# A four-layer block in split float32: gate and up by token, the first norm on transposed rows, and the last unit by token tile

## Chip, core, metric

One core of one Trainium2 chip runs the whole program. The metric is the device time of one execution in microseconds (us), the median of three runs.

## What is computed

The program is two pairs of layers on 256 tokens of width 1024: a gated delta rule mixer and a block attention mixer, then two layers with attention and a feed-forward part each. Everything is float32. The change touches the first norm, the two feed-forward parts and the end:

```python
def rms_norm(x, g):
    xf = x.astype(jnp.float32)
    y = xf * lax.rsqrt(jnp.mean(xf * xf, axis=-1, keepdims=True) + EPS)
    return (y * g.astype(jnp.float32)).astype(x.dtype)
...
# first layer: x + gated_deltanet_mixer(rms_norm(x, a_norm_g[i]), a_w_in[i], ...)
# feed-forward of layers l0 and l1: h = rms_norm(x, ffn_norm)
#   x = x + (silu(h @ w_gate) * (h @ w_up)) @ w_down      w_gate, w_up: 1024 x 2816, w_down: 2816 x 1024
```

## The kernel before

Every large product is done on TensorE in three passes. A float32 weight piece is read by DMA into one of four slots of `raw`; ScalarE copies it to `whi` in the type fp32r (`hi`, line 629), VectorE writes what the copy lost to `wlo` (`lo`, line 1118), and the same is done with the activations (`xh`, `xl`). `three` (lines 1803 to 1807) issues high times high, high times low and low times high into the same PSUM tile. `whi` and `wlo` have two slots each. One **unit** is 4 blocks of 128 rows by 512 columns of a weight (1 MB); the 136 units (a few are smaller) are one numbered list, and counters carry the order: `lo_done` (two per unit, from VectorE), `unit_used` (one per unit, from TensorE), `acc_read["D"]` and `acc_read["A"]` (a PSUM accumulator has been read). Each engine's program is written out by hand, in the order in which it runs; no scheduler moves anything.

Two shapes of product exist. `fm` (feature by token) makes the weight block the stationary operand and streams 256 tokens: 12 matmuls of 256 columns for each 128 rows of the weight. `tm` (token by feature) makes the activation block stationary and streams 512 weight columns: 6 matmuls of 512 columns for the same work.

In a feed-forward part, `gate_up` makes FC = 11 **chunks** of two units: 256 columns of gate and 256 of up side by side. For each chunk TensorE runs `fm` (96 matmuls). The result has features on partitions, tokens along the row. VectorE multiplies gate by the spread row factor `rbc` (line 1657), ScalarE applies silu (line 1009), VectorE multiplies by up (line 1666) and splits the result into `hTh` and `hTl` (lines 1671, 1673), which the down projection uses as stationary operands. `rbc` holds 1/rms of each token along the row, alike on all partitions: `spread` (lines 1906 to 1913) makes it with two small products against the identity. Ten of the eleven chunks are in a hardware loop of five turns.

The first norm squares x on ScalarE, takes the root on VectorE by an integer guess and three Newton steps, scales the rows of x into `xn` on both engines, and then TensorE transposes the eight column blocks of both token tiles (16 transposes) into PSUM; ScalarE (`gained`) and VectorE (`lost`) split them with the gain. At the end, `lowered` adds the down projection to x, 512 columns at a time, and SyncE writes these 512 columns of both token tiles with one DMA.

Of the kernel before, what the change touches and what calls it, by code (L numbers as in the profile page):

```python
# [94 lines left out]
def block_kernel(nc, A, out):  # L95
    ctx = ExitStack()
    with ctx:
# [319 lines left out]
        SPREAD_BANK = dict(nb=5, nc=7, nf0=4, nf1=4)  # L417
# [4 lines left out]
        share("look", ("lat", "mqk"), mean=[1] * 2, y=[1] * 2)  # L422
        share("spread", ("nb", "nc", "nf0", "nf1"), rbc=[1] * 4)
        share("attn", ("b", "m", "f"), sc=(8, 8, 16), max=(16, 16, 32), exp=(16, 16, 32), p=(16, 16, 32),
              pT=(8, 8, 24), pTs=(8, 8, 24), pv=(8, 8, 16), out_hi=(2, 4, 8), out=(2, 4, 8), out_sb=(8, 4, 8))
        share("ff", ("ff0", "ff1"), scaled=(FC, FC), gate=(FC, FC), hi=(FC, FC), lo=(FC, FC), down=(1, 1))

        def step(name, what):
            return S(shared[name, what])
# [38 lines left out]
        def _(sp):  # L468
# [59 lines left out]
            for n in range(NT):  # L528
                sp.wait_ge(S("final_x"), n + 1)
                sp.dma_start(out[0, :, 512 * n:512 * (n + 1)].rearrange("(t p) d -> p t d", p=P),  # L530
                             x[:, :, 512 * n:512 * (n + 1)]).then_inc(S("out_done"), 16)
            sp.wait_ge(S("out_done"), 16 * NT)
# [3 lines left out]
        def _(pool):  # L536
# [10 lines left out]
            pool.wait_ge(*past("na", "T", 4))  # L547
# [66 lines left out]
        def _(act):  # L614
# [36 lines left out]
            def first_norm():  # L651

                ms, y, _ = rms["na"]
                for tt in range(NT):
                    act.wait_ge(S(f"x_in{tt}"), 16)
                    nc.scalar.activation(xn[:, tt, :], x[:, tt, :], ACT.Square,
                                         accum_out=ms[:, tt:tt + 1]).then_inc(step("na", "ss"), 1)
                hi(0, parts=(0,))
                act.wait_ge(*past("na", "root", 1))
                for a in (slice(0, 512), slice(512, D)):  # L660
                    nc.scalar.activation(xn[:, 1, a], x[:, 1, a], ACT.Copy, scale=y[:, 1:2]).then_inc(S("xn1"), 1)
                hi(0, parts=(1,))
                emitted[0] = 1
                act.wait_ge(S("cols_done"), 1)
                gained("na", 0, gain_a, xh, range(4))
# [337 lines left out]
            def feed_forward(n):  # L1003
                b, gs = U_GU[n], ffn[n][2]

                def gate(c, i=None):

                    act.wait_ge(*past(f"ff{n}", "scaled", c + 1 if i is None else i * 2 + (c + 1)))
                    nc.scalar.activation(gs[:, c % 2, :], gs[:, c % 2, :], ACT.Silu).then_inc(step(f"ff{n}", "gate"), 1)

                nc.scalar.preload_act_table(ACT.Silu)
                hi_until(b + 4)
# [6 lines left out]
                emitted[0] += 4 * (FC // 2)  # L1019

            between("nf0", gain_f0, xh, U_CO, 4, J_CO, U_GU[0], rows=True)
            feed_forward(0)
# [79 lines left out]
            feed_forward(1)  # L1102
# [4 lines left out]
        def _(dve):  # L1107
# [65 lines left out]
            def first_norm():  # L1173

                ms, y, _ = rms["na"]
                dve.wait_ge(*past("na", "ss", NT))
                root("na", ms, D)
                half_norm = lambda a: nc.vector.tensor_scalar(xn[:, 0, a], x[:, 0, a], y[:, 0:1], None, ALU.mult).then_inc(S("xn0"), 1)
                half_norm(slice(0, 512))
# [4 lines left out]
                emitted[0] = 1  # L1184
                lost("na", 0, gain_a, xh, xl, range(2, KT))
# [41 lines left out]
            dve.wait_ge(S("rows_T"), 1)  # L1227
            nc.vector.tensor_copy(cols[:, 0, 0:N_ROWS0], ps[:, 0, 0:N_ROWS0]).then_inc(S("cols_done"), 1)
# [420 lines left out]
            def feed_forward(n, name):  # L1649
                b, j = U_GU[n], J_GU[n]  # L1650
                hTh, hTl, gs, hid = ffn[n]
                d0 = read_by("D", j - 1)

                def gate(c, i=None):

                    dve.wait_ge(unit_used, b + 2 * c + 2 if i is None else i * 4 + (b + 2 * c + 2))
                    nc.vector.tensor_tensor(gs[:, c % 2, :].rearrange("p (m t) -> p m t", m=2),  # L1657
                                            ps[:, bank(j + c), :].rearrange("p (m t) -> p m t", m=2),
                                            rbc[:].unsqueeze(1).to_broadcast([P, 2, T]), ALU.mult)\
                        .then_inc(step(f"ff{n}", "scaled"), 1)  # L1660

                def hidden(c, i=None):

                    at_ = (lambda k: k) if i is None else (lambda k: i * 2 + k)
                    dve.wait_ge(*past(f"ff{n}", "gate", at_(c + 1)))
                    nc.vector.tensor_tensor(hid[:, c % 2, :], gs[:, c % 2, :], ps[:, bank(j + c) + 1, :], ALU.mult)\
                        .then_inc(acc_read["D"], 1)
                    dve.wait_ge(acc_read["D"], at_(d0 + c + 1))
                    k = slice(2 * c, 2 * c + 2) if i is None else bass.ds(i * 4 + 2 * c, 2)
                    src = hid[:, c % 2, :].rearrange("p (a t) -> p a t", a=2)  # L1670
                    nc.vector.tensor_copy(hTh[:, k, :], src).then_inc(step(f"ff{n}", "hi"), 1)
                    dve.wait_ge(*past(f"ff{n}", "hi", at_(c + 1)))
                    nc.vector.tensor_tensor(hTl[:, k, :], src, hTh[:, k, :].bitcast(F32), ALU.subtract)\
                        .then_inc(step(f"ff{n}", "lo"), 1)

                rstd(name)
                lo_until(b + 3)
                spread(name)
                gate(0)
# [8 lines left out]
                emitted[0] += 4 * (FC // 2)  # L1688

            def lowered(n, name):  # L1690
# [3 lines left out]
                def residual(c):  # L1694
                    if c:
                        dve.wait_ge(unit_used, U_DN[n] + FT // 2)
                    else:
                        dve.wait_ge(*past(f"ff{n}", "down", 1))
                    for tt in range(NT):
                        xs = x[:, tt, 512 * c:512 * c + 512]  # L1700
                        last = nc.vector.scalar_tensor_tensor(xs, ps[:, bank(j + c) + tt, :], y[:, tt:tt + 1], xs,
                                                              ALU.mult, ALU.add)
                    last.then_inc(S("final_x") if n else acc_read["D"], 1)
# [90 lines left out]
        def _(pe):  # L1794
# [14 lines left out]
            def tm(g, j, h_, l_, width=512, each=None, between=None, inside=None, after=None):  # L1809

                acc_free(j)
                for half in range(2):
                    if half and between:
                        between()
                    pe.wait_ge(lo_done, 2 * (g + half) + 1)
                    wh = whi[:, (g + half) % HIGH, 0:4 * width].rearrange("p (k n) -> p k n", k=4)
                    wl = wlo[:, (g + half) % LOW, 0:4 * width].rearrange("p (k n) -> p k n", k=4)
                    for k4 in range(4):
                        k = 4 * half + k4
                        if k4 == 2:  # L1820
                            pe.wait_ge(lo_done, 2 * (g + half) + 2)
# [93 lines left out]
            pe.wait_ge(S("const_in"), 32)  # L1915
            pe.wait_ge(S("rows_in"), 16 * 5)
            nc.tensor.transpose(ps[:, 0, 0:N_ROWS0], rows[0:N_ROWS0, 0, :], ident[0:N_ROWS0, 0:N_ROWS0]).then_inc(S("rows_T"), 1)
            pe.wait_ge(S("cols_done"), 1)
# [380 lines left out]
            def feed_forward(n, name, j_before, after=None):  # L2299
                b, j = U_GU[n], J_GU[n]  # L2300
                hTh, hTl, _, _ = ffn[n]
                fm(b, j, xh, xl, each=name, inside=lambda: turn_x(name, 1, x, j_before))
                spread(name)
# [8 lines left out]
                for u in range(FT // 2):  # L2312
# [6 lines left out]
                    for k4 in range(4):  # L2319
                        c, k = down_c(u, k4), down_k(u, k4)  # L2320
# [104 lines left out]
```

## Time and profile before

| What | us |
|---|---|
| median of 3 runs | 986.53 |
| lowest, highest | 986.35, 986.79 |
| the profiled execution, device time | 988.05 |
| its span in the trace | 986.3 |
| TensorE busy | 955.6 |
| VectorE busy | 636.7 |
| ScalarE busy | 484.2 |

The span is what the trace covers from the first instruction to the last event; device time adds what lies around it, 1.75 us for the profiled execution. Matmul ends are modelled, so the pace of TensorE is read from the distance between starts, not from one instruction's length.

### The profile page before, as it was taken

The page shows a single profiled execution, that of the slowest core. Times are in us where ns is not written, and L with a number is a line of the kernel's source. Part 1 is how long each engine was busy: PE and PEld are TensorE (multiplying, and loading weights), DVE is VectorE, ACT ScalarE, POOL GpSimd, SP SyncE. Part 2 cuts the span into 40 slices and gives each one's busy share as a digit, 9 for nine tenths or more (in the row PEclk, how much of TensorE's full clock was granted, in tenths as well). Part 3 has the DMA queues.
Part 4 walks back from the last instruction along what each step waited for, and adds up shares of the span by engine and source line. Part 5 has one row for each costly group of instructions (what it writes and reads, how often), then busy time and mean ns, then how long its engine had stood idle before and what let it go on. Part 6 is the DMA issues. An engine that isn't in the chain of part 4 may idle for free.

```text
span 986.3 us, 16045 instructions
## 1 busy us (share of the span) xinstructions
PE 955.6 (97%) x6292; PEld 851.5 (86%) x6292; DVE 636.7 (65%) x1091; ACT 484.2 (49%) x818; POOL 32.9 (3%) x43
## 2 busy tenths in 40 slices
PE   5999999999999999899999999999999999999998
PEld 5999999789989888668999998888766699999886
DVE  5786967765565688687665664566666575566543
ACT  5368432463565566556433443554656463343341
POOL 2001000000000012100000000010000000000000
PEclk9999989999999999999999999999999999999999
DMA  9434321346434455223555655555332255565550
GB/s 332 155 131 139 119 75 45 124 155 234 149 129 161 143 160 174 83 86 120 178 173 172 196 185 174 188 160 179 126 117 86 86 172 171 183 198 172 176 186 22
DMA packets 106280, 148.27 MB, mean 150 GB/s; under 512 B 12548, under 2 KB 59328, under 8 KB 106096
## 3 DMA queue, kind: packets, MB, share of 16 engines
q1 hardware_dynamic: 101998, 145.34, 45.9%
q0 software_dynamic: 704, 1.77, 0.5%
q10 hardware_dynamic: 3522, 0.39, 0.3%
q8 instruction: 38, 0.62, 0.3%
q14 instruction: 18, 0.15, 0.0%
HBM read 146.03 MB, written 1.45 MB: 150 GB/s over the span
## 4 chain that ended last, share of the span: by engine, by line
PE 88%; DVE 6%; ACT 3%; issue 1%; DMA 1%; SPq 0%; DVEq 0%; ACTq 0%
PE ps L1805 24%; PE ps L1806 24%; PE ps L1807 24%; PE ps L1895 4%; DVE wlo L1118 2%; PE ps L2014 1%; PE ps L2389 1%; ACT whi L629 1%; PE ps L2362 1%; PE ps L1931 1%; PE ps L2020 1%; DMA raw<-in_a_w_in 1%; PE ps L2388 1%; PE ps L2168 1%; DVE G L1264 0%
## 5 line engine op out<-in xcount | busy, mean ns | idle before, releaser
L629 ACT ACTIVATE whi<-raw 128x1024 fp32r<-128x1024 f32 (+1 forms) x272 | 271.0, 1044 | 304.9 <-PE ps L1807 302.4
L1118 DVE TENSOR_TENSOR wlo<-raw,whi 128x1024 fp32r<-128x1024 f32 (+1 forms) x272 | 319.4, 1215 | 144.7 <-ACT whi L629 144.4
L1805 PE MATMUL ps<-xh,whi 128*128 128x256 f32 x1088 | 312.0, 287 | 1.6 <-DVE wlo L1118 1.6
L1806 PE MATMUL ps<-xl,whi 128*128 128x256 f32 x1088 | 308.8, 284 | 0.0
L1807 PE MATMUL ps<-xh,wlo 128*128 128x256 f32 x1088 | 308.7, 284 | 0.0
L1805 PEld LDWEIGHTS ps<-xh,whi 128*128 128x128 f32 x1088 | 209.7, 193 | 2.6 <-issue 1.9
L1806 PEld LDWEIGHTS ps<-xl,whi 128*128 128x128 f32 x1088 | 209.8, 193 | 0.1
L1807 PEld LDWEIGHTS ps<-xh,wlo 128*128 128x128 f32 x1088 | 209.7, 193 | 0.0
L1805 PE MATMUL ps<-whi,xh 128*128 128x512 f32 (+1 forms) x192 | 79.0, 412 | 0.9 <-DVE wlo L1118 0.5
L1807 PE MATMUL ps<-whi,xl 128*128 128x512 f32 (+1 forms) x192 | 74.6, 389 | 0.0
L1806 PE MATMUL ps<-wlo,xh 128*128 128x512 f32 (+1 forms) x192 | 74.5, 388 | 0.0
L1805 PE MATMUL ps<-whi,hTh 128*128 128x512 f32 x176 | 69.6, 395 | 0.0
L1806 PE MATMUL ps<-wlo,hTh 128*128 128x512 f32 x176 | 69.5, 395 | 0.0
L1807 PE MATMUL ps<-whi,hTl 128*128 128x512 f32 x176 | 69.5, 395 | 0.0
L1805 PE MATMUL ps<-whi,zh 128*128 128x512 f32 x128 | 54.8, 428 | 1.7 <-DVE zl L1726 1.4
L1806 PE MATMUL ps<-wlo,zh 128*128 128x512 f32 x128 | 50.5, 395 | 0.0
L1807 PE MATMUL ps<-whi,zl 128*128 128x512 f32 x128 | 50.5, 395 | 0.0
L1805 PEld LDWEIGHTS ps<-whi,xh 128*128 128x128 f32 x192 | 36.1, 188 | 10.5 <-issue 3.9
L1657 DVE TENSOR_TENSOR gate_s<-ps,rbc 128x512 f32<-128x512 f32 x22 | 15.2, 692 | 46.2 <-PE ps L1807 46.2
L1807 PEld LDWEIGHTS ps<-whi,xl 128*128 128x128 f32 x192 | 36.0, 188 | 7.3
L1806 PEld LDWEIGHTS ps<-wlo,xh 128*128 128x128 f32 x192 | 36.2, 189 | 5.2
L1807 PEld LDWEIGHTS ps<-whi,hTl 128*128 128x128 f32 x176 | 33.0, 187 | 8.1
(385 smaller groups left out, 1240.6 us busy)
## 6 DMA issues: line engine op xcount, KB each, us to landing
raw<-in_l_w_gate SPq DMA_DIRECT2D x44, 512.0 KB, 3.9
raw<-in_l_w_up SPq DMA_DIRECT2D x44, 512.0 KB, 4.9
raw<-in_l_w_down SPq DMA_DIRECT2D x44, 512.0 KB, 4.6
raw<-in_l_w_in SPq DMA_DIRECT2D x36, 512.0 KB, 4.5
raw<-in_a_w_in SPq DMA_DIRECT2D x32, 512.0 KB, 4.6
raw<-in_w_kv SPq DMA_DIRECT2D x16, 512.0 KB, 4.8
raw<-in_b_w_in SPq DMA_DIRECT2D x16, 512.0 KB, 4.3
raw<-in_l_w_o SPq DMA_DIRECT2D x16, 512.0 KB, 4.4
```

What stands on the lines that cost most here:

```text
L629: nc.scalar.activation(whi[:, g % HIGH, a], raw[:, g % RAW, a], ACT.Copy).then_inc(hi_done, 1)
L1118: nc.vector.tensor_tensor(wlo[:, g % LOW, a], raw[:, g % RAW, a], whi[:, g % HIGH, a].bitcast(F32), ALU.subtract).then_inc(lo_done, 1)
L1657: nc.vector.tensor_tensor(gs[:, c % 2, :].rearrange("p (m t) -> p m t", m=2), ps[:, bank(j + c), :].rearrange("p (m t) -> p m t", m=2), rb ...
L1805: mm(o_, a_h, b_h, start=start, stop=False, skip_group_check=True)
L1806: mm(o_, a_h, b_l, start=False, stop=False, skip_group_check=True)
L1807: return mm(o_, a_l, b_h, start=False, stop=stop, skip_group_check=True)
L1895: last = nc.tensor.transpose(ps[:, b, P * n:P * n + P], s, ident)
L1931: last = mm(ps[:, b, k:k + 1], G[:, t, 256 * h + P * tt:256 * h + P * tt + P], C[:, ONES:ONES + 1], start=True, stop=True)
L2014: last = mm(ps[:, 4 + q_, P * n:P * n + P], G[:, 8, a], Y[:, a], start=True, stop=True)
L2020: last = mm(ps[:, 4 + q_, P * n:P * n + P], G[:, 10, a], G[:, 4, a], start=True, stop=True)
L2168: last = mm(o_, b_qT[:, h, P * tt:P * tt + P], b_kT[:, h, 0:keys], start=True, stop=True)
L2362: mm(ps[r, 7, 0:T], v(0), f_pT[:, h % 2, 0:T], start=True, stop=False, skip_group_check=True)
```

## The change

There are three edits.

1. In both feed-forward parts a chunk's gate and up are made with `tm`: tokens on partitions, the 512 columns (256 gate, 256 up) along the row. The row factor is then one number per partition, and ScalarE applies it inside silu, straight from PSUM, one activation for each token tile (`gate`); `rbc` and its `spread` are gone there. VectorE multiplies by up (`hidden`). The product must still be feature by token for the down projection, so TensorE transposes it, four 128 by 128 blocks for each chunk (`turn_hidden`), between the two units of the next chunk; for the last chunk before the second unit of the down projection. ScalarE then copies the transposed PSUM tile to `hTh` (`hidden_high`), and VectorE subtracts (`hidden_low`).
2. The first norm transposes raw x as soon as it is in. The root now comes from ScalarE (Ln and Exp) and one Newton step; the factor is spread (two products and a copy), and VectorE multiplies each of the eight transposed blocks by gain and factor into `xnT` (`scaled`), which ScalarE copies to `xh` and VectorE splits (`low`). Unit 1's split is moved in between these.
3. In the last unit of the last down projection the four blocks are run for token tile 0 and then for token tile 1; VectorE adds and SyncE writes each tile's last 512 columns by itself.

```diff
-        SPREAD_BANK = dict(nb=5, nc=7, nf0=4, nf1=4)
+        SPREAD_BANK = dict(na=3, nb=5, nc=7)
+        TURN_BANK = (6, 7)
...
+            for tt in range(NT):
+                sp.wait_ge(S("final_x"), tt + 2)
+                sp.dma_start(out[0, P * tt:P * tt + P, 512:D], x[:, tt, 512:D]).then_inc(S("out_done"), 16)
...
 # ScalarE, feed-forward
+                    act.wait_ge(unit_used, b + 2 * c + 2 if i is None else i * 4 + (b + 2 * c + 2))
+                    for tt in range(NT):
+                        last = nc.scalar.activation(gs[:, c % 2, 256 * tt:256 * tt + 256], ps[:, bank(j + c) + tt, 0:256],
+                                                    ACT.Silu, scale=r[:, tt:tt + 1])
...
                         hi(b + 2 * c + 2, i=i)
+                        hidden_high(c - 1, i)
                         hi(b + 2 * c + 3, i=i)
                         gate(c, i)
...
 # VectorE, first norm
+                mean("na", rms["na"][0], D)
+                refine("na")
+                dve.wait_ge(S("rows_T"), 1)
+                nc.vector.tensor_copy(cols[:, 0, 0:N_ROWS0], ps[:, 0, 0:N_ROWS0]).then_inc(S("cols_done"), 1)
+                spread("na")
+                dve.wait_ge(S("cols_done"), 1)
+                scaled(range(2))
                 lo(0, parts=(0,))
-                half_norm(slice(512, D))
-                lost("na", 0, gain_a, xh, xl, range(2))
+                low(range(2))
+                scaled(range(2, 4))
                 lo(0, parts=(1,))
-                emitted[0] = 1
-                lost("na", 0, gain_a, xh, xl, range(2, KT))
+                low(range(2, 4))
+                scaled((4, 5))
+                low((4, 5))
+                lo(1, parts=(0,))
+                scaled((6, 7))
+                low((6, 7))
+                lo(1, parts=(1,))
...
 # VectorE, feed-forward
                     for c in (1, 2):
                         lo(b + 2 * c + 2, i=i)
-                        gate(c, i)
+                        hidden_low(c - 1, i)
                         lo(b + 2 * c + 3, i=i)
                         hidden(c, i)
...
 # TensorE
-            for c in range(2):
-                pe.wait_ge(S("xn0"), c + 1)
-                pe.wait_ge(S("xn1"), c + 1)
-                turn_x("na", c, xn, None)
...
-                        fm(b + 2 * c, j + c, xh, xl, i=i, free=False)
+                        tm(b + 2 * c, j + c, xh, xl, i=i, between=lambda: turn_hidden(c - 1, i))
...
+                    tts = [(0, 1)]
+                    if n and u == FT // 2 - 1:
+                        tts = [(0,), (1,)]
+                    for part in tts:
```

TensorE, gate/up loop, where one chunk passes from its first unit to its second (`hid` is the product of silu(gate) and up, `C` the identity). Before, in the loop's first rows:

```order
L1805 MATMUL ps<-xh,whi 128x256
L1806 MATMUL ps<-xl,whi 128x256
L1807 MATMUL ps<-xh,wlo 128x256
L1805 MATMUL ps<-xh,whi 128x256
L1806 MATMUL ps<-xl,whi 128x256
```

After, in the middle of a chunk:

```order
L1845 MATMUL ps<-whi,xh 128x512
L1846 MATMUL ps<-wlo,xh 128x512
L1847 MATMUL ps<-whi,xl 128x512
L2349 REGISTER_ALU
L1937 MATMUL ps<-C,hid 128x128 x4
L1857 REGISTER_ALU
L1845 MATMUL ps<-whi,xh 128x512
L1846 MATMUL ps<-wlo,xh 128x512
```

The matmuls are of 512 columns in place of 256, half as many, and four transposes stand in between. VectorE at the start of the program, before, from the first scaled half row on (`st` holds the root, `cols` the gains):

```order
L1178 TENSOR_SCALAR xn<-x,st 128x512 [waits root_root]
L1118 TENSOR_TENSOR wlo<-raw,whi 128x1024 [waits hi_done]
L1178 TENSOR_SCALAR xn<-x,st 128x512
L1169 SCALAR_TENSOR_TENSOR xl<-ps,cols,xh 128x256 [waits norm_hi] x2
L1118 TENSOR_TENSOR wlo<-raw,whi 128x1024 [waits hi_done]
L1169 SCALAR_TENSOR_TENSOR xl<-ps,cols,xh 128x256 [waits norm_hi] x6
L1118 TENSOR_TENSOR wlo<-raw,whi 128x1024 [waits hi_done] x2
L1305 TENSOR_TENSOR wab_l<-wab,wab_h 128x128 [waits wab_hi]
```

VectorE at the same place after, from the copy of the spread factor on:

```order
L1253 COPY rbc<-ps 128x256 [waits spread_rbc]
L1203 SCALAR_TENSOR_TENSOR xn<-ps,cols,rbc 128x256 [waits norm_T,cols_done,dve_chain]
L1203 SCALAR_TENSOR_TENSOR xn<-ps,cols,rbc 128x256 [waits norm_T]
L1143 TENSOR_TENSOR wlo<-raw,whi 128x1024 [waits hi_done]
L1209 TENSOR_TENSOR xl<-xn,xh 128x256 [waits norm_hi] x2
L1203 SCALAR_TENSOR_TENSOR xn<-ps,cols,rbc 128x256 [waits norm_T] x2
L1143 TENSOR_TENSOR wlo<-raw,whi 128x1024 [waits hi_done]
L1209 TENSOR_TENSOR xl<-xn,xh 128x256 [waits norm_hi] x2
L1203 SCALAR_TENSOR_TENSOR xn<-ps,cols,rbc 128x256 [waits norm_T] x2
L1209 TENSOR_TENSOR xl<-xn,xh 128x256 [waits norm_hi] x2
L1143 TENSOR_TENSOR wlo<-raw,whi 128x1024 [waits hi_done]
```

Each transposed block now takes two VectorE instructions in place of one, and all four splits of weight units 0 and 1 stand among them (two more rows of `xn` and `xl` follow before the fourth).

## Rows read from the trace of the kernel before

**Rows 1.** The page: the span, and the busy time of TensorE (share, instructions).

```profile
span 986.3 us, 16045 instructions
...
PE 955.6 (97%) x6292; PEld 851.5 (86%) x6292; DVE 636.7 (65%) x1091; ACT 484.2 (49%) x818; POOL 32.9 (3%) x43
```

**Rows 2.** Timeline, ScalarE, gate/up (start us, us, what, xcount [idle <-releaser]).

```profile
496.62 2.01 ACT L629 ACTIVATE whi<-raw 128x1024 fp32r<-128x1024 f32 x2 [3.75 <-PE ps L1807]
...
502.38 2.01 ACT L629 ACTIVATE whi<-raw 128x1024 fp32r<-128x1024 f32 x2 [3.23 <-PE ps L1807]
```

**Rows 3.** Timeline, ScalarE, down projection of layer 0.

```profile
594.44 2.01 ACT L629 ACTIVATE whi<-raw 128x1024 fp32r<-128x1024 f32 x2 [3.13 <-PE ps L1807]
...
600.04 2.01 ACT L629 ACTIVATE whi<-raw 128x1024 fp32r<-128x1024 f32 x2 [3.59 <-PE ps L1807]
```

**Rows 4.** Timeline, TensorE, four transposes between matmuls of 512 columns.

```profile
681.26 0.39 PE L1807 MATMUL ps<-whi,xl 128*128 128x512 f32 x1
681.49 0.60 PE L1895 MATMUL ps<-C,f_qk 128*128 128x128 f32 x4
681.84 0.48 PE L1805 MATMUL ps<-whi,xh 128*128 128x512 f32 x1
682.16 0.39 PE L1806 MATMUL ps<-wlo,xh 128*128 128x512 f32 x1
```

**Rows 5.** Timeline, TensorE, the spread of the row factor in gate/up.

```profile
472.83 0.28 PE L1807 MATMUL ps<-xh,wlo 128*128 128x256 f32 x1
...
473.51 0.28 PE L1806 MATMUL ps<-xl,whi 128*128 128x256 f32 x1
```

**Rows 6.** Timeline and groups by form: gate/up after a chunk; a PSUM read.

```profile
497.71 2.36 DVE L1118 TENSOR_TENSOR wlo<-raw,whi 128x1024 fp32r<-128x1024 f32 x2 [0.40 <-ACT whi L629]
...
499.99 0.68 DVE L1666 TENSOR_TENSOR hid<-gate_s,ps 128x512 f32<-128x512 f32 x1
...
L715 ACT ACTIVATE G<-ps,cols 128x256 f32<-128x256 f32 x24 | 9.3, 471 | 0.0
```

**Rows 7.** Timeline, all engines, the first norm.

```profile
6.74 0.46 PE L1917 MATMUL ps<-C,G 121*128 121x121 f32 x1 [6.74 <-DMA C<-in_consts]
...
7.50 0.17 DVE L1137 TENSOR_SCALAR st<-st 128x2 f32<-128x2 f32 x1
...
11.62 3.65 PE L1895 MATMUL ps<-C,xn 128*128 128x128 f32 x16 [4.42 <-ACT xn L661]
...
14.92 0.56 PE L1805 MATMUL ps<-xh,whi 128*128 128x256 f32 x1
...
15.71 2.43 DVE L1169 SCALAR_TENSOR_TENSOR xl<-ps,cols,xh 128x256 fp32r<-128x256 f32 x6
```

**Rows 8.** Timeline, TensorE, first chunk: its pace changes; the 16-column product.

```profile
17.20 0.41 PE L1806 MATMUL ps<-xl,whi 128*128 128x256 f32 x1
17.41 0.32 PE L1807 MATMUL ps<-xh,wlo 128*128 128x256 f32 x1
17.57 0.28 PE L1805 MATMUL ps<-xh,whi 128*128 128x256 f32 x1
...
24.75 0.28 PE L1805 MATMUL ps<-xh,wab_h 128*16 128x256 f32 x1
```

**Rows 9.** By line (ns min/median/max) and by form: steps like the new.

```profile
L648 ACT ACTIVATE st<-st x2: 206/210/214, 361.2 to 391.0; 128x4 f32<-128x4 f32 x1, 128x32 f32<-128x32 f32 x1
...
L1726 DVE TENSOR_TENSOR zl<-f_o,zh 128x256 fp32r<-128x256 f32 x8 | 3.4, 419 | 3.5 <-ACT zh L1093 3.5
...
L1207 DVE COPY rbc<-ps x4: 406/416/425, 229.0 to 804.9; 128x256 f32<-128x256 f32 x4
```

**Rows 10.** Timeline and DMA queue (packets, MB, share), 975 to 987 us.

```profile
981.68 1.41 DVE L1701 SCALAR_TENSOR_TENSOR x<-ps,st,x 128x512 f32<-128x512 f32 x2 [7.62 <-PE ps L1807]
...
983.12 0.38 SPq L530 DMA_DIRECT2D out<-x  x1
...
q1 hardware_dynamic: 272, 0.52, 11.6%
```

More of the change, by code:

```diff
@@ L1651, in feed_forward @@
                 hTh, hTl, gs, hid = ffn[n]
[L1652 to L1660, printed above, removed]
@@ L1670, in hidden @@
[L1670 to L1674, printed above, removed]
+                    dve.wait_ge(step(f"ff{n}", "gate"), at_(past(f"ff{n}", "gate", c + 1)[1]))
@@ L1676, in feed_forward @@
                 rstd(name)
-                lo_until(b + 3)
-                spread(name)
-                gate(0)
                 lo_until(b + 4)
@@ L1694, in residual @@
                 def residual(c):
-                    if c:
+                    if c and not n:
                         dve.wait_ge(unit_used, U_DN[n] + FT // 2)
-                    else:
+                    elif not c:
                         dve.wait_ge(*past(f"ff{n}", "down", 1))
                     for tt in range(NT):
+                        if c and n:
+                            dve.wait_ge(*past(f"ff{n}", "down", 2)) if tt == 0 else dve.wait_ge(unit_used, U_DN[n] + FT // 2)
                         xs = x[:, tt, 512 * c:512 * c + 512]
@@ L1702, in residual @@
                                                               ALU.mult, ALU.add)
-                    last.then_inc(S("final_x") if n else acc_read["D"], 1)
+                        if c and n:
+                            last.then_inc(S("final_x"), 1)
+                    if not (c and n):
+                        last.then_inc(S("final_x") if n else acc_read["D"], 1)
                 return residual
@@ L1807, in three, with tm @@
                 return mm(o_, a_l, b_h, start=False, stop=stop, skip_group_check=True)
-            def tm(g, j, h_, l_, width=512, each=None, between=None, inside=None, after=None):
-                acc_free(j)
+            def tm(g, j, h_, l_, width=512, each=None, between=None, inside=None, after=None, i=None):
+                low = lambda n: n if i is None else i * 8 + n
+                if i is None:
+                    acc_free(j)
                 for half in range(2):
@@ L1814, in tm @@
                         between()
-                    pe.wait_ge(lo_done, 2 * (g + half) + 1)
+                    pe.wait_ge(lo_done, low(2 * (g + half) + 1))
                     wh = whi[:, (g + half) % HIGH, 0:4 * width].rearrange("p (k n) -> p k n", k=4)
@@ L1820, in tm @@
                         if k4 == 2:
-                            pe.wait_ge(lo_done, 2 * (g + half) + 2)
+                            pe.wait_ge(lo_done, low(2 * (g + half) + 2))
                         if k == 2 and inside:
@@ L2300, in feed_forward, with turn_hidden @@
                 b, j = U_GU[n], J_GU[n]
-                hTh, hTl, _, _ = ffn[n]
-                fm(b, j, xh, xl, each=name, inside=lambda: turn_x(name, 1, x, j_before))
-                spread(name)
+                hTh, hTl, _, hid = ffn[n]
+                def turn_hidden(c, i=None):
+                    d_ = read_by("D", J_GU[n] + c)
+                    pe.wait_ge(acc_read["D"], d_ if i is None else i * 2 + d_)
+                    turn(step(f"ff{n}", "turned"), TURN_BANK[c % 2],
+                         [hid[:, c % 2, T * tt + P * f:T * tt + P * f + P] for f in range(2) for tt in range(NT)])
+                tm(b, j, xh, xl, each=name, inside=lambda: turn_x(name, 1, x, j_before))
                 with pe.Fori(0, FC // 2) as i:
```

119 lines of the change are left out of this document (74 added, 45 removed).

## Prediction

> **What bounds the kernel now.** I read the page first: TensorE is busy for 955.6 of the 986.3 us of the span, VectorE for 636.7 and ScalarE for 484.2 [rows 1]. So time comes off only where TensorE's stream gets shorter, or at the two ends, where it waits or is done. Busy time does not price a matmul here, since each one's drawn end lies inside the next, so I then read the timeline for the distance between starts. In gate/up ScalarE starts a split each time TensorE finishes a unit; two of these starts lie 5.76 us apart [rows 2], which is 48 matmuls of 256 columns at 0.120 us. In the down projection, which already streams 512 columns, they lie 5.60 us apart [rows 3]: 24 matmuls at 0.2333 us. In both it is ScalarE that waits, over 3 us of each unit, and for TensorE; TensorE's starts show no gap. Last I read the ends. TensorE has constants at 6.74 but starts its 16 transposes at 11.62, after a wait of 4.42 for the scaled rows, and its first real matmul at 14.92 [rows 7]. At the end VectorE begins at 981.68 with two additions, and the last write is issued at 983.12 [rows 10].
>
> **The products of gate and up.** A chunk is two units. It goes from 2 x 5.76 = 11.52 us to 2 x 5.60 = 11.20 us: the same multiplications in half as many matmuls, each with twice the columns. That is 0.32 us a chunk; for 22 chunks (11 in each of two layers) -7.0 us. I take the down projection's pace, since it has the same two operand roles, the same type and the same 512 columns.
>
> The Trainium skill (TensorE: Matmul & The Clock Gate, section Back-to-back issue gap) puts the isolated gap at N/2.4 plus about 2.5 ns, which would be 109.2 ns for 256 columns and 215.8 ns for 512; by it the edit would save only 0.12 us a chunk, or 2.7 us in all. The rows differ from it (120 and 233.3 ns), and the measurement decides.
>
> **The transposes.** Each chunk gains four transposes. The trace has just this group inside a stream of 512-column matmuls: last matmul at 681.26, four transposes from 681.49, the next matmul at 681.84 and its follower at 682.16 [rows 4]. From the first to the last is 0.90 us, where two paces would be 0.467; so a group costs 0.43 us, including the longer step behind it. TensorE runs in order, so nothing hides it: 22 x 0.43 = +9.5 us. The saving does not pay for them: a chunk is 0.11 us longer, 11.63 for 11.52.
>
> **The spreads.** Two products against the identity went between matmuls at 472.83 and 473.51 [rows 5]: 0.68 us where two paces are 0.24. Both layers lose them: -0.9 us.
>
> Sum of the feed-forward edits: -7.0 + 9.5 - 0.9 = +1.6 us.
>
> **What hides the rest of them.** ScalarE and VectorE get other work, which costs nothing while it is early enough. Take a chunk's end as zero. ScalarE splits the next unit for 2.01 us [rows 2] and then does two silus of 128x256 from PSUM, each at most the 0.47 us of the scaled PSUM read [rows 6]: done by 3.0. VectorE starts its 2.36 us of `lo` at 1.09 (497.71 against 496.62) and then multiplies for 0.68 [rows 2, 6]: done at 4.2. The transposes are due at 5.60. So `hidden` is 1.4 us early. Behind it, `hidden_high` waits for the transposes, but ScalarE first has 2.01 us of split to do; it is free for them at 2.0 after the chunk's middle, needs at most 0.94 (twice the 0.47 of half the width), and VectorE, busy with `lo` until 3.5, subtracts by 4.3. The next splits wait for TensorE until 5.6, so nothing queued behind these waits is late. If this cover went, each 0.1 us of lateness would cost 20 x 0.1 = 2 us.
>
> **The start.** TensorE can transpose raw x from 6.74. Before, 16 transposes went from 11.62 to 14.9 [rows 7], 0.2 us each; so they are done near 10.0, the gain rows' transpose and the spread products follow (3 to 5 more at 0.2), until about 11.2. The root is earlier: mean at 7.50 [rows 7], two lookups of 0.21 [rows 9] and three short steps give 8.8. VectorE copies the factor (0.42 [rows 9]) and is ready at 11.75. From there it is VectorE that sets the pace. Its steps are 8 `scaled` at 0.39 us (six like them take 2.43 with the last one's drain [rows 7]), 8 `low` of at most 0.42 [rows 9] and 4 halves of `lo` at 1.18 [rows 6]. The first matmul needs two `scaled`, one `lo`, one `low`: 11.75 + 0.8 + 1.2 + 0.4 = 14.1, which is 0.8 us before 14.92. But all twenty steps are 3.1 + 3.2 + 4.7 = 11.0 us, some 1.3 of waits for ScalarE's copies come on top (unit 1's second half is split on ScalarE only behind the copies of the last two blocks), so `lo` of unit 1 ends near 24.0, and `wab_l`, queued behind it, near 24.2. The 16-column product that needs it stood at 24.75 before [rows 8]. So TensorE, however early it starts, gets at most 0.5 us here. What else it needs: block 4 waits for the first half of unit 1, at 20.5. Its own pace adds to that. Before, matmuls came every 0.21 us up to 17.4 and every 0.12 from 17.57 [rows 8]; TensorE had been issuing without a pause since 11.62. Now it stops near 11.2 and resumes at 14.1. If it speeds up at the same time as before, it ends the sixth block at 24.3 (-0.4); if it needs three microseconds more, at 25.5 (+0.8). I take -0.2, near the former. The two paces are nearly one to two, like TensorE's two clock levels of 1.2 and 2.4 GHz; no row tells when the level will change after the new pause, so both cases stay in the range.
>
> **The end.** The last unit has the same 24 matmuls, in another order. Tile 0's addition and write happen under tile 1's 2.8 us. Behind the last matmul stand one addition in place of two, -0.70 us (half of 1.41), and a write of half the size: the last 0.52 MB take 11.6% of the 12 us window, 1.4 us [rows 10], so half is -0.7. The write's size may count for less, since its fixed part stays; bounds -0.7 and -1.4, and I take -1.4, as the DMA share is proportional to bytes.
>
> **Sum.** +1.6 - 0.2 - 1.4 = 0.0 us on a span of 986.3, in an execution of 988.05; the median of the runs is 986.53, and the sum is carried over to it: 986.5. What a measurement of this kernel can tell from no change is about 0.2%, 2.0 us.
>
> **Rivals.**
> - *The products are late for their transposes* (slower). It decides once `hidden` slips by more than the 1.4 us above. For it: silu with a per-partition factor on PSUM does not occur in the trace, and it is two instructions for one. Against it: the nearest row is 0.47 us, and it would need 1.2 us each. With 0.3 us of lateness in 20 chunks: +6, 992.5. Chance 0.04.
> - *512-column matmuls save less in this loop* (slower). If gate/up streams at a fixed small surplus over the columns, the saving is 2.7 instead of 7.0 us: 990.8. Against it: rows 3 show 5.60 over whole units of like work. Chance 0.03. This is the page's gap rule.
> - *TensorE resumes slowly and stays slow longer, and the write gains nothing*: +1.0 and +0.7 on the sum, 988.2 to 988.6. For it: the pause of 3 us. Chance 0.10, half of it past the 2 us bound.
> - *The transposes cost less* (faster). If the follower's longer step (0.08) vanished and the group cost 0.33, it would give 22 x 0.10 = 2.2 us back: 984.3. Against it: the eight groups of four in the trace show the same step. Chance 0.07.
> - *The forecast*, all hidden and only the sum: 0.76, own range 985.2 to 988.0.
>
> **Chances.** Faster: 0.07 and 0.02 of the forecast's lower edge, 0.09. Slower: 0.04 + 0.03 + 0.05, 0.12. Same: 0.79. The range is 984.9 to 988.3; it holds the bounds of the start (-0.5 to +0.8) and of the end, and leaves out the two slow rivals and most of the fast one.
>
> **What would show it.** Splits of ScalarE in the gate/up loop alternate 5.60 and 6.03 us apart, 11.63 for a chunk, with no wait before the transposes. First real matmul near 14.1, the 16-column product near 24.4. The last write 0.75 us behind the last matmul, and the span's end 1.4 us nearer to it. I am wrong if a chunk is not 11.6 us, if TensorE waits for `hid`, or if the first chunk ends a microsecond off.

## The result, and the profile after

The changed kernel takes 982.88 us (median of 16 runs), the kernel before 987.99 us in the same session (16 runs): a ratio of 0.9957 [0.9946, 0.9968], so it is faster, by 0.3 to 0.5%. The ratio divides the means (983.67 by 987.89 us, 4.2 us apart, where the medians are 5.1 apart); one run of the 16, 1574.22 us at a granted clock of 0.56, is a slow one and is left out, as is one of 1901.35 us of d64 below. The forecast was no change, 986.5 us with a range from 984.9. The page of the kernel after:

```profile
span 981.0 us, 14099 instructions
...
PE 953.2 (97%) x5320; PEld 806.2 (82%) x5320; DVE 611.0 (62%) x1045; ACT 498.6 (51%) x862; POOL 32.9 (3%) x43
```

Against [rows 1] the span is 5.3 us shorter, and TensorE is still busy for 97% of it. Its timeline on ScalarE in the gate/up loop answers to [rows 2]:

```profile
484.52 2.01 ACT L632 ACTIVATE whi<-raw 128x1024 fp32r<-128x1024 f32 x2 [3.42 <-PE ps L1847]
486.43 0.82 ACT L1021 ACTIVATE gate_s<-ps,st 128x256 f32<-128x256 f32 x2
489.96 2.01 ACT L632 ACTIVATE whi<-raw 128x1024 fp32r<-128x1024 f32 x2 [2.71 <-PE ps L1847]
491.87 0.58 ACT L1030 ACTIVATE hTh<-ps 128x512 f32 x1
495.87 2.01 ACT L632 ACTIVATE whi<-raw 128x1024 fp32r<-128x1024 f32 x2 [3.42 <-PE ps L1847]
```

Read the distances between the splits: 5.44 us for the unit without transposes and 5.91 with them. A chunk is 11.35 us where the prediction had 11.63 and the kernel before 11.52, so the saving does pay for the transposes. The down projection has not moved: 5.60 us a unit, as in [rows 3].

```profile
598.38 2.01 ACT L632 ACTIVATE whi<-raw 128x1024 fp32r<-128x1024 f32 x2 [3.15 <-PE ps L1847]
603.98 2.01 ACT L632 ACTIVATE whi<-raw 128x1024 fp32r<-128x1024 f32 x2 [3.59 <-PE ps L1847]
```

So one kernel streams 512-column matmuls at two paces: 24 in 5.44 us (0.2267 us each) in gate/up, 24 in 5.60 us (0.2333) in the down projection. TensorE's rows around the transposes, as in [rows 4]:

```profile
489.31 0.39 PE L1846 MATMUL ps<-wlo,xh 128*128 128x512 f32 x1
489.53 0.39 PE L1847 MATMUL ps<-whi,xl 128*128 128x512 f32 x1
489.76 0.60 PE L1937 MATMUL ps<-C,hid 128*128 128x128 f32 x4
490.12 0.48 PE L1845 MATMUL ps<-whi,xh 128*128 128x512 f32 x1
490.43 0.39 PE L1846 MATMUL ps<-wlo,xh 128*128 128x512 f32 x1
490.66 0.40 PE L1847 MATMUL ps<-whi,xl 128*128 128x512 f32 x1
```

From 489.53 to 490.43 are 0.90 us, as before. The next steps are 0.23 instead of 0.227, so the unit as a whole pays 5.91 - 5.44 = 0.47 us. No row of TensorE in the loop waits for `hid`. VectorE's rows show why:

```profile
485.61 2.36 DVE L1143 TENSOR_TENSOR wlo<-raw,whi 128x1024 fp32r<-128x1024 f32 x2 [2.95 <-ACT whi L632]
487.89 0.68 DVE L1701 TENSOR_TENSOR hid<-gate_s,ps 128x512 f32<-128x512 f32 x1
491.05 2.36 DVE L1143 TENSOR_TENSOR wlo<-raw,whi 128x1024 fp32r<-128x1024 f32 x2 [2.48 <-ACT whi L632]
493.33 0.68 DVE L1710 TENSOR_TENSOR hTl<-ps,hTh 128x512 f32 x1
```

`hid` is done at 488.57, 1.19 us ahead of the transposes at 489.76. The start, all engines, for [rows 7] and [rows 8]:

```profile
7.12 3.67 PE L1937 MATMUL ps<-C,x 128*128 128x128 f32 x16 [7.12 <-DMA C<-in_consts]
...
11.43 0.42 DVE L1253 COPY rbc<-ps 128x256 f32<-128x256 f32 x1
...
14.38 0.55 PE L1845 MATMUL ps<-xh,whi 128*128 128x256 f32 x1 [2.99 <-DVE xl L1209]
...
17.29 0.41 PE L1846 MATMUL ps<-xl,whi 128*128 128x256 f32 x1
17.50 0.32 PE L1847 MATMUL ps<-xh,wlo 128*128 128x256 f32 x1
17.66 0.28 PE L1845 MATMUL ps<-xh,whi 128*128 128x256 f32 x1
...
24.49 0.28 PE L1845 MATMUL ps<-xh,wab_h 128*16 128x256 f32 x1
```

The first matmul is 0.54 us earlier than the 14.92 of [rows 7], the 16-column product 0.26 us earlier than in [rows 8]. At the end, all engines (answering to [rows 10]):

```profile
977.40 0.39 PE L1847 MATMUL ps<-whi,hTl 128*128 128x512 f32 x1
977.82 0.75 DVE L1738 SCALAR_TENSOR_TENSOR x<-ps,st,x 128x512 f32<-128x512 f32 x1 [2.04 <-PE ps L1847]
978.60 0.34 SPq L534 DMA_DIRECT2D out<-x  x1
```

From the last write's issue to the end of the span are 2.4 us, where it was 986.3 - 983.12 = 3.2. From the last matmul's start (981.25 before, 977.40 after) to the end it was 5.05 us and is 3.60.

The waits of TensorE (engine, line, what it waited for: us, times, longest) are nearly the same list in both kernels; the first norm's 4.4 us for `xn` (before) have become 3.0 us for `xl`:

```profile
PE ps L1845 <- DVE wlo L1143: 5.0, 5, 1.7
PE ps L1845 <- DVE xl L1209: 3.0, 1, 3.0
PE ps L2261 <- DVE c_buf L1663: 2.0, 1, 2.0
```

**Where the 5.3 us of the two traces come from.** Steps of the feed-forward loops: products -14.1 (22 chunks of 11.52 - 10.88 us), transposes +10.3 (22 x 0.47), spreads -0.9, together -4.7; read between the splits on both sides of the two feed-forward parts it is -2.3 and -2.2, so -4.5. Start -0.3 (the distance between the two kernels' rows from the 16-column product to 122 us), and -0.3 more between 122 and 174 us, where the two kernels run the same instructions. End -1.45. That is -6.55. In the third stage after gives 1.2 us back: `ch` to `m_qkT` takes 50.54 us for 49.33. There TensorE went on at half pace after a wait. The kernel after:

```profile
399.49 0.89 PE L2261 MATMUL ps<-c_buf,C 128*128 128x256 f32 x2 [2.02 <-DVE c_buf L1663]
400.17 0.64 PE L2262 MATMUL ps<-c_buf,C 128*128 128x128 f32 x2
400.60 0.63 PE L2263 MATMUL ps<-c_buf,C 128*128 128x128 f32 x2
```

and the kernel before:

```profile
400.10 0.70 PE L2218 MATMUL ps<-c_buf,C 128*128 128x256 f32 x2 [2.04 <-DVE c_buf L1619]
400.63 0.38 PE L2219 MATMUL ps<-c_buf,C 128*128 128x128 f32 x2
400.85 0.39 PE L2220 MATMUL ps<-c_buf,C 128*128 128x128 f32 x2
```

Two transposes come in 0.43 us and in 0.22, behind waits of the same length. The granted clock says the same: over 400 to 405 us it is 0.67 in after and 1.00 in before, part of the stretch at 1.2 GHz for 2.4. The change did not bring it: p2 and p3 below, which have nothing of the feed-forward edits, show it, and a1, which has all of the change, does not. It is one reason that runs of one kernel lie 3 to 5 us apart, and that stages are compared in traces here and totals only as ratios of many runs.

### The profile page after: what moved, and what is told of

Read it like the earlier page. It is cut to its first block, busy times and chain, and to the rows that moved or that the text cites. A ratio compares the mean times of both kernels' runs of the same rounds, so it can differ in the third digit from the quotient of the medians.

```text
span 981.0 us, 14099 instructions
## 1 busy us (share of the span) xinstructions
PE 953.2 (97%) x5320; PEld 806.2 (82%) x5320; DVE 611.0 (62%) x1045; ACT 498.6 (51%) x862; POOL 32.9 (3%) x43
## 3 DMA queue, kind: packets, MB, share of 16 engines
HBM read 146.03 MB, written 1.45 MB: 150 GB/s over the span
## 4 chain that ended last, share of the span: by engine, by line
PE 89%; DVE 7%; ACT 3%; issue 1%; DMA 1%; SPq 0%; ACTq 0%; DVEq 0%
PE ps L1845 24%; PE ps L1847 24%; PE ps L1846 24%; PE ps L1937 5%; DVE wlo L1143 2%; PE ps L2057 1%; PE ps L2444 1%; ACT whi L632 1%; PE ps L2417 1%; PE ps L1974 1%; PE ps L2063 1%; PE ps L2443 1%; PE ps L2211 1%; DMA C<-in_consts 1%; DVE G L1308 0%
## 5 line engine op out<-in xcount | busy, mean ns | idle before, releaser
L1845 PE MATMUL ps<-whi,xh 128*128 128x512 f32 (+1 forms) x544 | 218.0, 401 | 0.9 <-DVE wlo L1143 0.5
L1847 PE MATMUL ps<-whi,xl 128*128 128x512 f32 (+1 forms) x544 | 211.9, 390 | 0.0
L1846 PE MATMUL ps<-wlo,xh 128*128 128x512 f32 (+1 forms) x544 | 211.5, 389 | 0.0
L1846 PEld LDWEIGHTS ps<-wlo,xh 128*128 128x128 f32 x544 | 102.4, 188 | 18.4
L1845 PE MATMUL ps<-xh,whi 128*128 128x256 f32 x384 | 112.4, 293 | 4.6 <-DVE xl L1209 3.0
L1846 PE MATMUL ps<-xl,whi 128*128 128x256 f32 x384 | 109.7, 286 | 0.0
L1847 PE MATMUL ps<-xh,wlo 128*128 128x256 f32 x384 | 109.6, 286 | 0.0
L1845 PEld LDWEIGHTS ps<-xh,whi 128*128 128x128 f32 x384 | 74.6, 194 | 5.6 <-issue 5.0
L1846 PEld LDWEIGHTS ps<-xl,whi 128*128 128x128 f32 x384 | 74.7, 195 | 0.1
L1847 PEld LDWEIGHTS ps<-xh,wlo 128*128 128x128 f32 x384 | 74.7, 195 | 0.0
```

Of the source, the lines that this page charges most:

```text
L1845: mm(o_, a_h, b_h, start=start, stop=False, skip_group_check=True)
L1846: mm(o_, a_h, b_l, start=False, stop=False, skip_group_check=True)
L1847: return mm(o_, a_l, b_h, start=False, stop=stop, skip_group_check=True)
```

## The experiments

Only the pace of the products is off by more than 1 us: -14.1 for -7.0. The prediction took it from rows of `hTh` (0.2333). But the kernel before already had 512-column matmuls at the other pace, with `xh` as the held operand (the second name; the streamed one stands first), in the first product of layer 1:

```profile
651.04 0.39 PE L1805 MATMUL ps<-whi,xh 128*128 128x512 f32 x1
...
653.53 0.39 PE L1807 MATMUL ps<-whi,xl 128*128 128x512 f32 x1
```

**One part alone.** p1 is the feed-forward edits without the start and the end, p2 the first norm alone, p3 the last unit alone.

```diff
 # p1, against after
-                    if n and u == FT // 2 - 1:
+                    if False:
...
 # p2, against before
+                scaled(range(2))
                 lo(0, parts=(0,))
-                half_norm(slice(512, D))
-                lost("na", 0, gain_a, xh, xl, range(2))
+                low(range(2))
...
 # p3, against before
+                    if n and u == FT // 2 - 1:
+                        tts = [(0,), (1,)]
```

> The kernel before with the feed-forward edit alone (token by feature products and the transposes), first norm and end as before. From the two traces (the stretch from the first gate/up matmul to the end of each layer's down projection) I expect -4.5 us, of the changed kernel's -5.3 us in the span; the prediction's own step had +1.6. A rival, that start and end carry the gain and this edit none, would give 0 to +1.6.

Measured: 983.29 us, 0.9947 [0.9930, 0.9965].

> The kernel before with the first norm's edit alone. Prediction's step: -0.2 us (-0.5 to +0.8). The trace of the changed kernel had its first product 0.54 us and the 16-column product 0.26 us earlier, 0.6 us from the 65th us on. I expect -0.3 to -0.6 in the trace, within 0.2% in time. Rival: the pause of TensorE between transposes and products makes it stay at the slow pace longer, +0.8.

Measured: 988.77 us, 1.0008 [0.9996, 1.0020].

> The kernel before with the last unit by token tile and the split last write alone. From the last matmul's start to the span's end 3.6 us in place of 5.05, so -1.45 us; the last matmul itself where it was. Rival: a write of half the size costs as much as a whole one, -0.7.

Measured: 987.45 us, 0.9989 [0.9978, 1.0000]; last matmul 982.57, span 986.2, so 3.63 us behind it for 5.05. The feed-forward edits hold the gain: p1 alone is as fast as all three within its interval. The start is nothing that the total can tell, the end about 1 us.

The traces suggest why the start gives nothing, though no run isolates it. In the four profiles with the old first norm (before, p1, a3, p3) TensorE goes from transposes straight into products and leaves the slow pace at 14.9 to 17.7 us without falling back in the first chunk. In the fourteen with the new one it waits for about 3 us in between and then has steps of 0.21 us until 17.1 to 20.2, in a1, its repetition, r4, d128 and d256 until 19.5 or later. TensorE in p3 (old start) and in a1 (new start), where the pace changes:

```profile
14.69 0.36 PE L1811 MATMUL ps<-xh,whi 128*128 128x256 f32 x1
14.89 0.28 PE L1812 MATMUL ps<-xl,whi 128*128 128x256 f32 x1
```

```profile
19.71 0.32 PE L1847 MATMUL ps<-xl,whi 128*128 128x256 f32 x1
19.88 0.29 PE L1848 MATMUL ps<-xh,wlo 128*128 128x256 f32 x1
```

The 16-column product comes at 23.4 to 24.8 us with the old start and at 24.0 to 25.8 with the new.

**The later tiles 32 bytes on.** a1 is after, a3 is before, each with one pad behind `posi`; a1 was run a second time.

```diff
+        sb("pad", [P, 8])
```

> The changed kernel with 32 unused bytes per partition ahead of the activation tiles zh, zl, hTh and hTl (and all that is allocated behind them), which moves their start from 32 past a multiple of 64 bytes to a multiple of 64, where xh and xl already lie. Theory A (the place of the stationary tile sets the pace): matmuls of 512 columns with hTh, hTl, zh, zl stationary go from 0.2333 to 0.2267 us; 528 in the two down projections and 384 with zh give 912 x 0.0067 = 6.1 us less than the changed kernel, near 976.8 in device time. Theory B (the pace belongs to the stage, by what else runs in it): no change of pace, time that of the changed kernel, 982.9.

Measured: 979.06 us, 0.9910 [0.9891, 0.9930]. `hTh`'s pace went from 0.2333 to 0.2268 and `zh`'s from 0.2333 to 0.2278; `xh`'s stayed at 0.2275. ScalarE in the down projection of a1, for [rows 3]:

```profile
602.51 2.01 ACT L633 ACTIVATE whi<-raw 128x1024 fp32r<-128x1024 f32 x2 [3.04 <-PE ps L1848]
607.95 2.01 ACT L633 ACTIVATE whi<-raw 128x1024 fp32r<-128x1024 f32 x2 [3.43 <-PE ps L1848]
```

5.44 us for 5.60. By the paces it should gain (515 + 158) x 0.0065 = 4.4 us on after, and 982.88 - 979.06 is 3.8. The expected 6.1 counted all 912 matmuls; the 4.4 counts those that stand in unbroken series.

> The kernel before with the same 32 bytes of padding. Theory A: the same 912 matmuls are faster by 0.0067 us, -6.1 us, near 980.4 where the kernel before has 986.5. Theory B: no change.

Measured: 982.08 us, 0.9937 [0.9916, 0.9957]. The unchanged kernel gains as much from 32 unused bytes as from the whole change: `hTh`'s pace is 0.2268 here too. What the tile is used for did not change, so it is not what made these matmuls slow.

> The padded kernel a1_align64 once more, beside the three others on the same chip, as their yardstick: 979 as before, 0.2268 us with hTh and 0.2272 us with xh stationary.

Measured: 978.44 us, 0.9909 [0.9892, 0.9925].

**`xh` and `xl` 32 bytes on, and the weights instead.** The second pad of a2 puts what follows at the same distance from the weights as `xh`, 32 bytes. a4 is a1 with `whi` and `wlo` moved instead; since a further pad behind them moves `x` and all later tiles by 64, the distance is 32 there too, at another place.

```diff
+        sb("pad0", [P, 8])
         xh = sb("xh", [P, KT, T], F32R)
         xl = sb("xl", [P, KT, T], F32R)
+        sb("pad1", [P, 8])
```

> The changed kernel with xh and xl moved by 32 bytes, so that they start 32 past a multiple of 64; all else stays on its side of the 64. Theory A: the matmuls of 512 columns with xh or xl stationary, some 1,584, go from 0.2267 to 0.2333 us: +10.6 us, near 993.4, and a gate/up chunk from 11.35 to 11.67 us. Theory B: 982.9 and 11.35 us.

Measured: 989.53 us, 1.0009 [0.9995, 1.0022]. ScalarE in gate/up of a2:

```profile
485.67 2.01 ACT L634 ACTIVATE whi<-raw 128x1024 fp32r<-128x1024 f32 x2 [3.54 <-PE ps L1849]
491.27 2.01 ACT L634 ACTIVATE whi<-raw 128x1024 fp32r<-128x1024 f32 x2 [2.87 <-PE ps L1849]
497.31 2.01 ACT L634 ACTIVATE whi<-raw 128x1024 fp32r<-128x1024 f32 x2 [3.54 <-PE ps L1849]
```

5.60 and 6.04 us, a chunk of 11.64: this is the prediction's chunk (5.60, 6.03, 11.63), and the gain is gone. The other 256-column stages showed something new: streaming `xh` at this offset goes at 0.1181 us a matmul for 0.1206. TensorE in a2 and in after, at the same place:

```profile
59.74 0.28 PE L1849 MATMUL ps<-xh,wlo 128*128 128x256 f32 x1
...
60.44 0.28 PE L1849 MATMUL ps<-xh,wlo 128*128 128x256 f32 x1
```

```profile
59.74 0.28 PE L1845 MATMUL ps<-xh,whi 128*128 128x256 f32 x1
...
60.46 0.28 PE L1845 MATMUL ps<-xh,whi 128*128 128x256 f32 x1
```

Six steps in 0.70 and in 0.72 us. The offset that costs a 512-column matmul 6 ns gives a 256-column one back 2 ns.

> The padded kernel a1_align64 with whi and wlo moved by 32 bytes (all other tiles keep their side of the 64). They are the streamed operand of the 512-column matmuls and the stationary one of the 256-column ones. If a stationary tile 32 past the 64 costs 0.0067 us in any role and size, the 1,152 to 1,344 matmuls of 256 columns go from 0.120 to 0.127 us, +8 to +9 us. If a streamed tile there is faster by 0.002 us, as the 256-column matmuls with xh streamed were in a2_xh_off32 (0.118 for 0.120), the 2,544 of 512 columns give -5 us. Together about +4 us over a1_align64. Rival, that only activation tiles matter: no change, 979.

Measured: 990.21 us, 1.0013 [1.0000, 1.0026]; paces 0.2332, 0.2333 and 0.1180, as in a2.

**The transposes.** t1 does one transpose a chunk in place of four; three quarters of what `hTh` gets are then stale, so it leaves out part of the product.

```diff
-                         [hid[:, c % 2, T * tt + P * f:T * tt + P * f + P] for f in range(2) for tt in range(NT)])
+                         [hid[:, c % 2, T * tt + P * f:T * tt + P * f + P] for f in range(1) for tt in range(1)])
```

> The changed kernel with one transpose a chunk in place of four; three quarters of the transposed product are left out, so it computes something else. The price of the transposes: if each costs 0.108 us and the group has no fixed part, 22 x 3 x 0.108 = -7.1 us and a step from one unit to the next of 5.44 + 0.15 us; if the group has a fixed part of 0.1 us or more, -5 us and 5.44 + 0.2 or more.

Measured: 975.47 us, 0.9872 [0.9852, 0.9891]. ScalarE in gate/up of t1:

```profile
484.39 2.01 ACT L632 ACTIVATE whi<-raw 128x1024 fp32r<-128x1024 f32 x2 [3.08 <-PE ps L1847]
489.83 2.01 ACT L632 ACTIVATE whi<-raw 128x1024 fp32r<-128x1024 f32 x2 [2.71 <-PE ps L1847]
495.40 2.01 ACT L632 ACTIVATE whi<-raw 128x1024 fp32r<-128x1024 f32 x2 [3.08 <-PE ps L1847]
```

5.44 and 5.57 us: one transpose costs 0.13 us, four 0.47. So there is no fixed part worth naming, and 66 fewer save 66 x 0.113 = 7.5 us, which is 982.88 - 975.47 = 7.4.

**Distance or place, and how far apart.** r1 is a1 with everything from `whi` on moved by 32 bytes alike. r2 moves `xh` by 16 bytes, and d64, d128, d256 move `xh` and `xl` alone by 64, 128 and 256; in r2 the longer tiles also brought `xl` to 80 bytes and `zh` and `hTh` to 128. (`o` is 16, 32 or 64 floats.)

```diff
 # r1
+        sb("pad2", [P, 8])
         whi = sb("whi", [P, HIGH, UNIT], F32R)
...
 # d64, d128, d256
+        xh, xl = (sb(n, [P, KT * T + 64], F32R)[:, o:KT * T + o].rearrange("p (k t) -> p k t", k=KT) for n in ("xh", "xl"))
```

> The padded kernel a1_align64 with whi, wlo and every tile behind them moved by 32 bytes, so that streamed and stationary tiles are again alike, but all 32 past a multiple of 64. If the pace depends on whether the two operands' starts differ (relative theory): 512-column matmuls 0.2267 us and 256-column ones 0.120 us, as in a1_align64, time near 979. If it depends on the multiple of 64 itself (absolute theory): 0.2333 and 0.118, time near 990 as with only the weights moved.

Measured: 978.84 us, 0.9918 [0.9897, 0.9938], all paces those of a1. With a2 and a4, which have one distance at two places and one pace, this shows that it is the distance between the two tiles' starts, not the place of either.

> The padded kernel a1_align64 with xh and xl 16 bytes past a multiple of 64 and all else on a multiple. If only the 32-byte halves count: the gate/up pace stays 0.2267 us, time 979. If any difference counts: 0.2333 us or more for the 1,584 matmuls with xh stationary, +10.6 us, near 989.

Measured: 989.98 us, 1.0029 [1.0012, 1.0046].

> The padded kernel a1_align64 with xh and xl moved by 64 bytes against whi and wlo; all other tiles keep a multiple of 256 bytes. Period 64: 0.2272 us with xh stationary, as in a1_align64. Period 128 or 256: slower, up to 0.2333 us (+10 us over a1_align64).

Measured: 986.72 us, 0.9971 [0.9953, 0.9988].

> As d64_xh, by 128 bytes. Period 64 or 128: 0.2272 us. Period 256: slower, up to 0.2333 us; r2's hTh and zh, 128 bytes off, had 0.2324 and 0.2332.

Measured: 985.09 us, 0.9980 [0.9960, 0.9999].

> As d64_xh, by 256 bytes. Each of the three periods gives 0.2272 us and the time of a1_align64, near 979; a longer period would give up to 0.2333 us.

Measured: 980.62 us, 0.9924 [0.9897, 0.9950]. Over a1 the three are +7.7, +6.0 and +1.6 us. The first two are under the expected +10, which left out that streaming `xh` gets faster; the ratios of d256 and a1 overlap.

The paces by the distance between the starts of the held or streamed tile and of the weights, modulo 256 bytes (us between starts; `xh`, and `hTh` where it differs):

| distance | 512 columns, `xh` held | 512 columns, `hTh` held | 256 columns, `xh` streamed |
|---|---|---|---|
| 0 (before, after, a1, a3, r1, p1) | 0.2272 to 0.2279 | 0.2267 to 0.2270 (a1, a3, r1, d64, d128, d256) | 0.1201 to 0.1206 |
| 16, `xl` 80 (r2) | 0.2333 | | 0.1191 |
| 32 (a2, a4) | 0.2332, 0.2333 | 0.2333 | 0.1180, 0.1181 |
| 64 (d64) | 0.2333 | | 0.1184 |
| 128 (d128; `hTh` of r2, r3) | 0.2333 | 0.2324, 0.2323 | 0.1196 |
| 224 (before, after) | | 0.2333 | |
| 256 (d256) | 0.2274 | | 0.1205 |

Of the distances tried, only 0 and 256 give the short step at 512 columns. The names of my first kernels, and their expectations, speak of a period of 64 bytes; d64 and d128 contradict it, and 256 agrees.

**Each width at its own distance.** The token-streaming products of the first two norms read a copy of the view 32 bytes on (`xh_s`, `xl_s`), the 512-column ones stay at distance 0 but for the 144 of `z`, which read the copy too. In r3 the longer tiles put `xl` 64, `xl_s` 96 and `hTh` 128 bytes off by mistake; r4 pads by 256 bytes instead.

```diff
+        (xh, xh_s), (xl, xl_s) = ([t[:, o:KT * T + o].rearrange("p (k t) -> p k t", k=KT) for o in (0, 8)]
+                                  for t in (sb(n, [P, KT * T + 64], F32R) for n in ("xh", "xl")))
...
-                fm(U_QKV + 2 * p, J_QKV + p, xh, xl, ...
+                fm(U_QKV + 2 * p, J_QKV + p, xh_s, xl_s, ...
```

> The padded kernel a1_align64 with xh and xl written and read 32 bytes further on for the first norm's and the second's products, most of which stream them in 256-column matmuls; everywhere else the tiles stay. The 960 matmuls of 256 columns there should go from 0.1201 to 0.1181 us (-1.9 us) and the 144 of 512 columns (z) from 0.2267 to 0.2333 us (+1.0 us): about -1 us, too little for the runs to tell from none; the paces will show it.

Measured: 985.54 us, 0.9974 [0.9956, 0.9992]; 0.2309 for `xh` and `xl` together, 0.2323 for `hTh`, 0.1179 streamed. The mistake shows the table from its other side: the streamed pace is the short one, and the 512-column ones are lost.

> The padded kernel a1_align64 with xh and xl 32 bytes further on for the first two norms' products only, all other tiles a multiple of 256 bytes apart. The 960 matmuls of 256 columns there at 0.1181 in place of 0.1201 us, -1.9 us; the 144 of 512 columns in them at 0.2333, +1.0 us; elsewhere xh, zh and hTh stationary stay at 0.2272, 0.2280 and 0.2268 us. About 1 us under a1_align64, near 978.

Measured: 977.01 us, 0.9879 [0.9855, 0.9903]: faster than before and after, with 0.2276, 0.2268 and 0.1184. Its page:

```profile
span 976.3 us, 14099 instructions
...
PE 947.9 (97%) x5320; PEld 804.9 (82%) x5320; DVE 610.8 (63%) x1045; ACT 498.2 (51%) x862; POOL 32.9 (3%) x43
```

The same instructions as in the kernel after, 5.3 us less of TensorE. Against a1 the paces say 1025 x 0.0021 = 2.2 us, less the 144 x 0.0066 = 1.0 us that `z` should cost; the totals (978.44 and 979.06 against 977.01) agree, but the intervals of the ratios overlap.

## Why the prediction was wrong, point by point

- **What bounds it**: right. TensorE has no new wait in the loops, and the feed-forward stages moved by what their instructions cost.
- **The products, the step that failed**: "I take the down projection's pace, since it has the same two operand roles, the same type and the same 512 columns." These three are the same, and the paces differ all the same: 0.2267 for 0.2333 us, because `xh` starts at a multiple of 256 bytes from the weights and `hTh` 32 bytes beside one (a1, a2, a3, a4, r1). The term was -14.1, not -7.0, and the conclusion drawn from it, that the saving does not pay for the transposes, fell with it. That the failed step is this one is shown by a2, in which only the distance is changed and the chunk is the predicted one. With 0.2267 in its place and all else as predicted, the sum would be -14.1 + 9.5 - 0.9 - 0.2 - 1.4 = -7.1: faster, and by more than the 4 to 5 us measured; the transposes cost 0.8 more, and the third stage gave back 1.2 in the trace, which no term had.
- **The transposes**: +9.5 predicted, +10.3 measured. The row group left out the steps of 0.23 us behind it. The rival that they cost less fell: t1 puts each at 0.11 to 0.13 us.
- **The spreads**: -0.9, as the stretch was worth. In the trace the two products are four matmuls of 128 columns, so they are the price of four.
- **The cover**: held, with 1.19 us for the predicted 1.4. The two silus took 0.82 us together and the copy of `hTh` 0.58, within the bounds of 0.94 each.
- **The start**: first matmul at 14.38 for 14.1. VectorE was ready at 11.85 for 11.75 (the constants had come 0.38 us later than in the trace before), and its steps to the first product took 2.53 us for 2.35. The 16-column product is 0.26 us earlier, near the predicted 0.2. But that is one pair of profiles. The rival of a slow start did not show in after, where the pace changed at 17.5 us as in [rows 8]; in a1, its repetition, d128 and d256 it did, with the 16-column product 0.6 to 1.0 us later than in before. p2's ratio, 1.0008 [0.9996, 1.0020], has no gain in it either, so the term of -0.2 is neither confirmed nor refuted, and its closeness in after is luck. In these first microseconds the steps have to be read and not the granted clock, which is 1.00 over 15 to 18 us in before and in a1 although both step at 0.21 us there.
- **The end**: -1.4 predicted, -1.45 in the trace of after, -1.42 in p3.
- **The range**: it had no case for another pace on the fast side. The pace was a row for another tile and should have carried a bound of its own from the nearest other rows, 22 x 48 x 0.0066 = 7.0 us further down. The rival on the slow side used the rule that the Trainium skill (TensorE: Matmul & The Clock Gate, Back-to-back issue gap) has for the gap of an isolated matmul, by which 512 columns would be 215.8 ns and 256 would be 109.2. No distance gave either: the least paces measured here are 0.2267 and 0.1179 us.

What stays open: why the distance matters, and why it works the other way round for 256 columns. The matmuls of one width here always differ from those of the other in what is held and what is streamed, so width and role were not told apart. Distances of 160 and 192 bytes were not tried; 80 and 96 stood only in `xl` and `xl_s`, beside an `xh` at 16 and an `xh_s` at 32. And what decides whether the half-paced stretch of the third stage comes: before, a1 (twice), a3, r3 and the three d kernels lack it (49.05 to 49.4 us, granted clock 1.00 over 400 to 405 us), after, a2, a4, p1, p2, p3, t1, r1, r2 and r4 have it (50.4 to 50.6 us, granted clock 0.66 to 0.83).

## What to carry to other kernels

Before you take a pace from rows of "the same" matmul, list the paces of all rows of that shape, grouped by both operands; where two groups differ by 3%, either can be yours, and both bounds belong in the sum. In a kernel bound by TensorE, compare the start addresses of the streamed and the held tile: 32 unused bytes were worth 4 us here, as much as the whole rewrite of gate and up. A price of 7 ns on an instruction that stands there a thousand times is a bigger term than any wait at the ends.

## What the runs showed of the hardware

- Matmuls of 4-byte elements with 512 columns follow each other every 0.2267 to 0.2279 us if the starts of the two SBUF tiles are equal modulo 256 bytes, and every 0.2323 to 0.2333 us at distances of 16 (with `xl` at 80), 32, 64, 128 and 224. With 256 columns and the roles exchanged it is 0.1201 to 0.1206 against 0.1179 (32 and 96 bytes, r3) to 0.1196 (128).
- 128x128 transposes inside such a stream cost 0.11 to 0.13 us each, without a fixed part.
- After a wait of 2.02 us TensorE went on at half pace for a stretch in one profile (granted clock 0.67 over 400 to 405 us), and after 2.04 us it did not in another (1.00).
- At the start TensorE changed from 0.21 us a matmul to 0.12 at 14.9 to 17.7 us where products followed the transposes directly (four profiles), and stepped at 0.21 us until 17.1 to 20.2 us where it had waited about 3 us in between (fourteen profiles); in some of these a few steps of 0.12 came first, as in p2 from 14.62 to 14.98 us.
